# Token roots of the second half applied to the input, another load order, and taps shared 19 to 12, in the first projection of a two-block transformer kernel

## The chip, the cores and the metric

The kernel runs on one core of a Trainium2 chip, as one program. The metric is the device time in microseconds (us) of one execution; smaller is better. A core has four compute engines that matter here, each with its own queue of instructions in a fixed order: TensorE (PE in the rows; PEld is its weight load), VectorE (DVE), ScalarE (ACT) and GpSimd (POOL). SyncE (SP) and ACT issue DMAs. The queues meet only through semaphores.

## The reference, cut to what matters

Two transformer blocks follow each other on 1024 tokens of width 1024, all in float32. The change touches only the head of the first one:

```python
hn = rms_norm(h, mix_pre_g)             # h is x, the input
proj = hn @ w_in                        # 1024 x 1792
q, k, v, u = split(proj)                # 512, 128, 128 and 1024 columns
attn_out = sliding_window_attention(q, k, v, attn_sinks, rel_bias)
a, gate = split(u)                      # 512 and 512 columns
h = a * sigmoid(gate)
h = depthwise_conv(h, conv_dw) + conv_dw_b    # 31 taps, causal, 512 channels
```

`rms_norm` scales each token by its own number, the inverse root of the mean square of its row (the "token root"), and each column by a gain. The token root commutes with the product by `w_in`, so it may be put on before it or behind it.

## The kernel before, in words

**Products.** A float32 product is done as three passes: each operand is cut into a high part (`WH` of the weights, `AH` of the rows) and a low part (`WL`, `AL`), and `mm3` adds high by high, high by low and low by high (L512 to L514). ACT makes the high parts (`send_to`, L472, for weights; `x_turned_hi`, L1061, for the input), DVE the low parts in this stage (`low_by_dve_to`, L478; `x_turned_lo`, L1067). The weights come in chunks of 128x1024: 0 to 7 are the eight column groups of `u`, 8 to 13 are k, v, q0 to q3 and 14 onwards belong to the attention over `mem`. Five slots hold them in turn, and two landing buffers. SP issues the load of a chunk once DVE has made the low part of the chunk two before it.

**The first projection** (`mixer1_pe`, `mixer1_act`, `mixer1_dve`, `mixer1_pool`). A unit is 24 matmuls of 128x512: one column group `i` (0 gate, 1 value) of channel group `c`, for one half `th` of the tokens, held in one of the eight banks of `P`. The input comes turned (`xt`, features across partitions), so `AH` and `AL` are made from it at once, without the token root. The rows of `x` come a second time, unturned, in eight pieces of 128 tokens; ACT squares and sums them (`x_square`, L1046), DVE adds epsilon (`x_root`, L1051), POOL takes the inverse root (L587), PE turns it (`token_roots_pe`, L1089) and DVE copies it as a row (`token_roots_dve`, L1095). Behind each unit DVE multiplies the product by the token roots: `gate` (L1389) into `SG`, `values` (L1395) in place, `rooted` (L1395) in place for k, v and q. ACT puts the sigmoid on `SG`, and `glu` (L1404, L1408) multiplies both into `hp`, the input of the convolution.

**The convolution** is done on three engines beside the products. DVE has all 31 taps of channel groups 1 and 3 (`split_tap`: `even`, `odd`, `sum` and a few joining steps, of 128x512 each; `rows` is L1224) and the first `SHARED` = 16 taps of group 2 (`whole`, L1203 and L1206, 128x1024 each). Group 0 and the other 15 taps of group 2 go to ACT and POOL: ACT multiplies (`some_products`, L1281), POOL adds (`pool_taps`, L1293). Two product buffers lie between them, so ACT is at most two ahead. How many taps stand between two other steps is written out by hand: `some_taps(n)` on DVE and `some_products(n)` on ACT.

**What follows.** `kv_copy` on ACT takes k, v and q out of PSUM; PE turns v (L1154) behind q0 once both halves of `v1t` are there, and ACT copies the result (L1364). Then comes `swa_pe`, `swa_act`, `swa_dve`, `swa_pool`: 32 steps of sliding-window attention. A step is scores on PE (L1569), bias, sink and negated maximum on DVE (`maxima`, L1774), the exponential on ACT (L1692), the division on POOL (L1840), turning on PE (L1580), a copy (L1683), values on PE (L1594). ACT's first exponential waits for a sink column which POOL writes (L1834) behind its last tap of group 2.

## Time and profile before

| | us |
|---|---|
| median of 3 runs | 2318.41 |
| lowest and highest | 2317.93, 2319.03 |
| the profiled execution's own time | 2316.59 |
| its span in the trace | 2314.8 |
| PE busy | 2268.0 (98% of the span) |
| DVE, ACT, POOL busy | 1363.7, 1038.2, 1018.3 |

Over the whole span PE is busy nearly all the time. The page's 40 slices of 58 us each show the exceptions: PE's digit is 8 in the first, 9 and 7 in the second and third and again 7 in the fourth slice, and 9 in nearly all the others. The clock granted to PE is shown in tenths: 9 throughout but for one 8 in the fourth slice. All that the change touches lies in these first 200 us, so the whole argument is made there. Times in the rows are counted from the span's start.

### The profile page before, as it was taken

The page shows a single profiled execution, that of the slowest core. Times are in us where ns is not written, and L with a number is a line of the kernel's source. Part 1 is how long each engine was busy: PE and PEld are TensorE (multiplying, and loading weights), DVE is VectorE, ACT ScalarE, POOL GpSimd, SP SyncE. Part 2 cuts the span into 40 slices and gives each one's busy share as a digit, 9 for nine tenths or more (in the row PEclk, how much of TensorE's full clock was granted, in tenths as well). Part 3 has the DMA queues.
Part 4 walks back from the last instruction along what each step waited for, and adds up shares of the span by engine and source line. Part 5 has one row for each costly group of instructions (what it writes and reads, how often), then busy time and mean ns, then how long its engine had stood idle before and what let it go on. Part 6 is the DMA issues. An engine that isn't in the chain of part 4 may idle for free.

```text
span 2314.8 us, 30725 instructions
## 1 busy us (share of the span) xinstructions
PE 2268.0 (98%) x11474; PEld 1895.0 (82%) x11474; DVE 1363.7 (59%) x2166; ACT 1038.2 (45%) x2060; POOL 1018.3 (44%) x873
## 2 busy tenths in 40 slices
PE   8977999999999999999999999999999999999998
PEld 7866788888888888888998878888888888888887
DVE  5897524955354576777543776153594544447776
ACT  6566734532323244446635765134453323334543
POOL 2777624388787800023112022121348878770003
PEclk9998999999999999999999999999999999999999
DMA  6121224233333368664102001243223323336855
GB/s 212 46 64 65 65 91 129 90 119 107 98 117 106 119 223 272 220 233 131 35 10 72 20 6 46 64 164 119 96 60 119 119 87 121 105 126 245 288 208 200
DMA packets 218980, 278.48 MB, mean 120 GB/s; under 512 B 16396, under 2 KB 142988, under 8 KB 215760
## 3 DMA queue, kind: packets, MB, share of 16 engines
q1 hardware_dynamic: 198912, 212.74, 29.1%
q10 hardware_dynamic: 19920, 63.78, 7.0%
q8 instruction: 91, 1.49, 0.3%
q14 instruction: 57, 0.47, 0.1%
HBM read 208.30 MB, written 68.17 MB: 119 GB/s over the span
## 4 chain that ended last, share of the span: by engine, by line
PE 86%; DVE 5%; ACT 3%; POOL 3%; DMA 1%; issue 1%; SPq 0%; ACTq 0%; POOLq 0%; DVEq 0%
PE P L512 25%; PE P L514 25%; PE P L513 25%; PE P L3208 3%; POOL acc L1293 2%; PE P L3227 2%; PE P L3243 2%; PE P L3165 1%; PE P L524 1%; DVE P L1206 1%; PE P L1569 1%; DVE wl L478 1%; DVE P L1241 1%; DMA x<-in_x_dram 1%; ACT wh L472 1%
## 5 line engine op out<-in xcount | busy, mean ns | idle before, releaser
L512 PE MATMUL P<-ah,wh 128*128 128x512 f32 x1120 | 439.7, 393 | 4.0 <-ACT v L1364 2.2
L514 PE MATMUL P<-ah,wl 128*128 128x512 f32 x1120 | 436.8, 390 | 0.0
L513 PE MATMUL P<-al,wh 128*128 128x512 f32 x1120 | 436.6, 390 | 0.0
L512 PE MATMUL P<-wh,ah 128*128 128x512 f32 (+2 forms) x1128 | 426.0, 378 | 0.0
L514 PE MATMUL P<-wh,al 128*128 128x512 f32 (+2 forms) x1128 | 423.3, 375 | 0.0
L513 PE MATMUL P<-wl,ah 128*128 128x512 f32 (+2 forms) x1128 | 422.9, 375 | 0.0
L594 POOL TENSOR_TENSOR stats<-stats,epsc 128x1 f32<-128x1 f32 x70 | 27.8, 397 | 632.8 <-ACT xn L2054 420.9
L512 PEld LDWEIGHTS P<-ah,wh 128*128 128x128 f32 x1120 | 211.1, 188 | 47.7 <-ACT v L1364 2.7
L514 PEld LDWEIGHTS P<-ah,wl 128*128 128x128 f32 x1120 | 210.8, 188 | 44.2
L513 PEld LDWEIGHTS P<-al,wh 128*128 128x128 f32 x1120 | 211.0, 188 | 43.0
L514 PEld LDWEIGHTS P<-wh,al 128*128 128x128 f32 x1128 | 212.2, 188 | 36.9
L512 PEld LDWEIGHTS P<-wh,ah 128*128 128x128 f32 x1128 | 212.3, 188 | 36.6 <-issue 0.3
L513 PEld LDWEIGHTS P<-wl,ah 128*128 128x128 f32 x1128 | 212.4, 188 | 36.0
L3009 POOL TENSOR_TENSOR wl<-ws,wh 128x512 fp32r<-128x512 f32 x154 | 204.2, 1348 | 3.1
L3009 POOL TENSOR_TENSOR wl<-stage,wh 128x512 fp32r<-128x512 f32 x128 | 181.7, 1436 | 48.4 <-DVE al L542 33.0
L478 POOL TENSOR_TENSOR wl<-stage,wh 128x1024 fp32r<-128x1024 f32 (+3 forms) x42 | 96.8, 2309 | 217.8 <-ACT wh L472 216.8
L2539 ACT ACTIVATE wh<-ws 128x512 fp32r<-128x512 f32 x160 | 96.5, 627 | 194.3 <-POOL ws L3002 188.7
L1293 POOL TENSOR_TENSOR acc<-acc,tap_product 128x512 f32<-128x512 f32 (+1 forms) x75 | 121.2, 1616 | 33.5 <-ACT tap_product L1281 24.1
L2692 ACT ACTIVATE ah<-rf 128x512 fp32r<-128x512 f32 x154 | 95.7, 621 | 67.1 <-DMA rf<-ff_rows 61.8
L2900 DVE TENSOR_TENSOR al<-rf,ah 128x512 fp32r<-128x512 f32 x154 | 105.3, 684 | 19.2 <-ACT ah L2692 19.2
L587 POOL TENSOR_TENSOR stats<-stats,nhalf 128x1 f32<-128x1 f32 (+2 forms) x100 | 72.9, 729 | 70.2 <-DVE stats L1051 34.2
L472 ACT ACTIVATE wh<-stage 128x1024 fp32r<-128x1024 f32 (+3 forms) x67 | 67.6, 1013 | 77.9 <-PE P L514 51.2
(389 smaller groups left out, 4427.0 us busy)
## 6 DMA issues: line engine op xcount, KB each, us to landing
rf<-ff_rows SPq DMA_DIRECT2D x154, 256.0 KB, 5.3
stage<-in_w_down_dram SPq DMA_DIRECT2D x110, 256.0 KB, 3.9
ff_rows<-sb ACTq DMA_DIRECT2D x22, 1024.0 KB, 5.0
stage<-in_w_gu_dram SPq DMA_DIRECT2D x44, 512.0 KB, 5.2
stage<-in_w_gate_dram SPq DMA_DIRECT2D x22, 512.0 KB, 4.2
stage<-in_w_up_dram SPq DMA_DIRECT2D x22, 512.0 KB, 5.2
ff_rows<-uo ACTq DMA_DIRECT2D x22, 512.0 KB, 3.0
stage<-in_w_down_dram SPq DMA_DIRECT2D x22, 512.0 KB, 5.8
```

The lines of the kernel that those rows point to most:

```text
L472: e.activation(WH[n % RING][:, 0:plan[n][0]], stage[place(n)][:, 0:plan[n][0]], ACT.Copy).then_inc(*wh.up(n))
L478: port.e.tensor_tensor(WL[n % RING][:, 0:w], stage[place(n)][:, 0:w], WH[n % RING][:, 0:w].bitcast(F32), ALU.subtract).then_inc(*sig.up(n))
L512: e.matmul(out, lh, rh, start=start, stop=False, skip_group_check=onto)
L513: e.matmul(out, lh, rl, start=False, stop=False, skip_group_check=onto)
L514: return e.matmul(out, ll, rh, start=False, stop=stop, skip_group_check=onto)
L587: PL.e.tensor_tensor(r, v, nhalf[:, 0:n], ALU.pow).then_inc(*rs.up(key))
L1293: PL.e.tensor_tensor(acc[:, c, a:b], acc[:, c, a:b], tap_products[k % 2][:, 0:b - a], ALU.add).then_inc(*pt.up((c, a, w)))
L2539: AC.e.activation(hi, src, ACT.Copy).then_inc(*wh.up((self.name, (m, op))))
L2692: AC.e.activation(self.rows_place(u)[0], RF[b][:, :], ACT.Copy).then_inc(*ah.up((self.name, "split", u)))
L2900: DV.e.tensor_tensor(lo, RF[self.row_buffer(u)[0]][:, :], hi.bitcast(F32), ALU.subtract).then_inc(*al.up((self.name, "split", u)))
L3009: PL.e.tensor_tensor(lo, src, hi.bitcast(F32), ALU.subtract).then_inc(*wl.up((self.name, (m, op))))
L3208: ins = e.matmul(P[:, p[w // size], 0:n], self.q(h, i), part, start=y == 0, stop=y == len(keys) - 1)
```

## The change

**Token roots.** For the second half of the tokens (`th` = 1) `xt` itself is multiplied by the token roots on DVE (`x_rooted`), before the high and low parts are made from it. Behind the products of that half nothing multiplies any more: ACT takes the sigmoid straight out of PSUM, `glu` and `kv_copy` wait for PE instead of for DVE. The first half is as before.

**Load order.** The rows of tokens 512 to 1023 are read first (`ROW_ORDER`), two of them right behind the first weight chunks. Their squares stand between the input's high parts on ACT, and their roots are taken before those of the first half. The identity is loaded by SP, behind the first half of `xt`. PE begins with 12 matmuls on a zeroed tile in place of 24 transposes of the identity. `fed_unit` takes a unit's rows one by one as they come, for the first unit and for the first one of the second half.

**Taps.** `SHARED` is 19 instead of 16; the counts in `some_taps` and `some_products` are written anew (a `whole` tap counts 1.8); POOL clears `kp1` ahead of its taps instead of between group 0 and 2; in the KVQ loop there is one root multiplication per name, and the last low part (chunk 16) is left to the attention. The attention's `maxima` loop may take taps that are left over. Banks are dealt out anew: the roots and taps use banks 6 and 7.

```diff
-        for t in range(8):
-            row(t)
+    ROW_ORDER = (4, 5, 6, 7, 0, 1, 2, 3)
...
+    def x_rooted(k):
+        DV.wait_ge(l_xt2[k // 4], (k - k % 4, 1))
+        DV.wait_ge(ev, ("x_roots", 1))
+        DV.e.tensor_tensor(xt[:, k, 512:1024], xt[:, k, 512:1024], roots[:, 512:1024], ALU.mult).then_inc(*tk.up(("x", k)))
...
     def mixer1_pe():
         e = PE.e
-        PE.wait_ge(l_const, "ident")
-        for _ in range(24):
-            e.transpose(P[:, 7, 0:128], ident[:, :], ident[:, :])
-        first_unit()
+        PE.wait_ge(zf, "warm")
+        for _ in range(12):
+            e.matmul(P[:, 7, 0:128], causal[:, :], causal[:, :], start=True, stop=True)
+        fed_unit(0, 0, 0)
         u_unit(0, 1, 0)
+        token_roots_pe(1)
         u_unit(1, 0, 0)
         u_unit(1, 1, 0)
+        fed_unit(1, 0, 1)
         token_roots_pe(0)
-        u_unit(1, 0, 1)
-        token_roots_pe(1)
         u_unit(1, 1, 1)
...
-    SHARED = 16
+    SHARED = 19
...
         def gate(c, th):
-            AC.wait_ge(ev, ("gate", c, th))
+            if th:
+                AC.wait_ge(mm, (("u", c), 0, 1))
+                src = P[:, u_bank(c, 0, 1), :]
...
         for c in range(2, 4):
-            for th in range(2):
-                gate(c, th)
-                low_by_dve_to(2 * c + 2 + th)
-                some_taps(5)
-                values(c, th)
-                glu(c, th)
-                some_taps(5)
+            some_taps(9)
+            gate(c)
+            low_by_dve_to(2 * c + 2)
+            some_taps(5)
+            values(c)
+            glu(c, 0)
+            some_taps(12)
+            glu(c, 1)
+            low_by_dve_to(2 * c + 3)
             add_taps(c)
         low_by_dve_to(first["kvq"])
         for i, name in enumerate(KVQ):
-            for th in range(2):
-                rooted(KVQ_BANKS[name][th], th, (name, th), mm, (name, 0, th))
-                some_taps(6)
-                if th == 0:
-                    low_by_dve_to(first["kvq"] + i + 3)
+            rooted(KVQ_BANKS[name][0], (name, 0), mm, (name, 0, 0))
+            some_taps(7)
+            low_by_dve_to(first["kvq"] + min(i, 4) + 3)
+            some_taps(7)
...
-        some_taps(len(taps))
         for i in range(N1 + 4):
             if i < N1:
                 maxima(i)
+            if i < 8:
+                some_taps(2 if i < 7 else 2 * len(taps))
```

Where the instructions stand now is shown at three places on DVE. First, near the start, what DVE does once the low part of weight chunk 1 (`wl1_57`) is made. Before:

```order
L478 TENSOR_TENSOR wl1_57<-stage1_50,wh1_52 128x1024 [waits act_weight_hi]
L1067 SCALAR_TENSOR_TENSOR al_69<-xt_120,gx_81,ah_68 128x512 [waits act_rows_hi] x4
L478 TENSOR_TENSOR wl2_58<-stage0_49,wh2_53 128x1024 [waits act_weight_hi]
L1067 SCALAR_TENSOR_TENSOR al_69<-xt_120,gx_81,ah_68 128x512 [waits act_rows_hi] x4
L478 TENSOR_TENSOR wl3_59<-stage1_50,wh3_54 128x1024 [waits act_weight_hi]
```

and now, up to the chunk 3:

```order
L479 TENSOR_TENSOR wl1_57<-stage1_50,wh1_52 128x1024 [waits act_weight_hi]
L479 TENSOR_TENSOR wl2_58<-stage0_49,wh2_53 128x1024 [waits act_weight_hi]
L1058 TENSOR_SCALAR stats_78<-stats_78 128x4 [waits act_squares]
L1107 COPY token_roots_138<-P 128x512 [waits pe_transposes]
L1063 TENSOR_TENSOR xt_120<-xt_120,token_roots_138 128x512 [waits dve_evacuated,l_xt2_0]
L1063 TENSOR_TENSOR xt_120<-xt_120,token_roots_138 128x512
L1079 SCALAR_TENSOR_TENSOR al_69<-xt_120,gx_81,ah_68 128x512 [waits act_rows_hi]
L1063 TENSOR_TENSOR xt_120<-xt_120,token_roots_138 128x512
L1079 SCALAR_TENSOR_TENSOR al_69<-xt_120,gx_81,ah_68 128x512 [waits act_rows_hi]
L1063 TENSOR_TENSOR xt_120<-xt_120,token_roots_138 128x512
L1079 SCALAR_TENSOR_TENSOR al_69<-xt_120,gx_81,ah_68 128x512 [waits act_rows_hi]
L479 TENSOR_TENSOR wl3_59<-stage1_50,wh3_54 128x1024 [waits act_weight_hi]
```

The roots of one half (L1058, L1107) have moved ahead of the low parts of the second half, and each of those has a multiplication (L1063) before it.

Second, on DVE at k and v: L1395 (L1429 now) is the multiplication by the token roots, L1206 (L1227) a `whole` tap of group 2. Before:

```order
L1395 TENSOR_TENSOR P<-P,token_roots_138 128x512 [waits pe_products]
L1206 SCALAR_TENSOR_TENSOR P<-hp_124,cwt_134,P 128x1024 [waits dve_taps] x6
L478 TENSOR_TENSOR wl0_56<-stage0_49,wh0_51 128x1024 [waits act_weight_hi]
L478 TENSOR_TENSOR wl1_57<-stage1_50,wh1_52 128x1024 [waits act_weight_hi]
L1395 TENSOR_TENSOR P<-P,token_roots_138 128x512 [waits pe_products]
L1206 SCALAR_TENSOR_TENSOR P<-hp_124,cwt_134,P 128x1024 [waits dve_taps] x6
L1395 TENSOR_TENSOR P<-P,token_roots_138 128x512 [waits pe_products]
```

and now, with the root of v (first half) as the last row:

```order
L1429 TENSOR_TENSOR P<-P,token_roots_138 128x512 [waits pe_products]
L1227 SCALAR_TENSOR_TENSOR P<-hp_124,cwt_134,P 128x1024 [waits dve_taps] x4
L479 TENSOR_TENSOR wl0_56<-stage0_49,wh0_51 128x1024 [waits act_weight_hi]
L479 TENSOR_TENSOR wl1_57<-stage1_50,wh1_52 128x1024 [waits act_weight_hi]
L1227 SCALAR_TENSOR_TENSOR P<-hp_124,cwt_134,P 128x1024 [waits dve_taps] x4
L1429 TENSOR_TENSOR P<-P,token_roots_138 128x512 [waits pe_products]
```

One of three multiplications is gone here, and two `whole` taps fewer stand between the root of k and both chunk 10 and the root of v.

Third, on DVE at the seam to the attention: L1245 (L1266 now) is the last tap of group 3, L1774 (L1807) the first `maxima`. Before:

```order
L1241 SCALAR_TENSOR_TENSOR P<-hp_124,tap_sums_135,P 128x512 [waits dve_taps]
L1245 TENSOR_TENSOR acc_125<-P,acc_125 128x512 [waits dve_taps]
L478 TENSOR_TENSOR wl1_57<-stage0_49,wh1_52 128x1024 [waits act_weight_hi]
L1395 TENSOR_TENSOR P<-P,token_roots_138 128x512 [waits pe_products]
L1774 ISA s1_0_127,stats_78<-P,b1_126,nsink_76 128x128 [waits dve_small,pe_transposes,act_negated_biases,pe_scores]
```

and now:

```order
L1262 SCALAR_TENSOR_TENSOR P<-hp_124,tap_sums_135,P 128x512 [waits dve_taps]
L1266 TENSOR_TENSOR acc_125<-P,acc_125 128x512 [waits dve_taps]
L1429 TENSOR_TENSOR P<-P,token_roots_138 128x512 [waits pe_products]
L1807 ISA s1_0_127,stats_78<-P,b1_126,nsink_76 128x128 [waits dve_small,pe_transposes,act_negated_biases,pe_scores]
```

The low part of chunk 16 (`wl1_57`) has left this place, and no tap stands behind the first `maxima` in either kernel.

## Rows read from the trace of the kernel before

**Rows 1.** The page, part 1: busy us, share of the span, instructions

```profile
PE 2268.0 (98%) x11474; PEld 1895.0 (82%) x11474; DVE 1363.7 (59%) x2166; ACT 1038.2 (45%) x2060; POOL 1018.3 (44%) x873
```

**Rows 2.** Busy time by stretch: length, PE, PEld, DVE, ACT, POOL, clock, DMA, GB/s

```profile
10.00:20.00 10.00, 10.00 (x46) 8.65 (x44) 8.37 (x11) 7.55 (x11) 0.00 (x0) 1.00 1.04 324
...
120.00:130.00 10.00, 8.74 (x39) 6.96 (x38) 9.89 (x8) 5.24 (x9) 6.84 (x5) 1.00 0.47 170
130.00:140.00 10.00, 5.04 (x23) 3.84 (x21) 9.72 (x11) 5.36 (x9) 7.56 (x6) 0.97 0.15 40
140.00:150.00 10.00, 6.19 (x20) 5.26 (x21) 10.00 (x14) 6.13 (x9) 8.46 (x6) 0.52 0.18 52
...
180.00:190.00 10.00, 3.69 (x21) 3.03 (x19) 9.97 (x15) 6.41 (x7) 9.03 (x5) 0.85 0.00 0
```

**Rows 3.** PE in order of time: start, us, instruction, [idle before it <- releaser]

```profile
143.81 1.94 PE L1154 MATMUL P<-ident,v1t 128*128 128x128 f32 x8 [8.77 <-ACT v1t L1349]
...
191.96 2.08 PE L1569 MATMUL P<-kp,q 128*128 128x128 f32 x8 [8.27 <-DVE stats L1774]
197.73 0.66 PE L1580 MATMUL P<-ident,s 128*128 128x128 f32 x2 [3.70 <-POOL s L1840]
```

**Rows 4.** DVE by line, 50.8 to 191.3 us: busy, mean ns | idle before

```profile
L478 DVE TENSOR_TENSOR wl<-stage,wh 128x1024 fp32r<-128x1024 f32 x12 | 21.3, 1785 | 10.3 <-ACT wh L472 10.3
...
L1206 DVE SCALAR_TENSOR_TENSOR P<-hp,cwt,P 128x1024 f32<-128x1024 f32 x14 | 18.0, 1287 | 0.4
L1395 DVE TENSOR_TENSOR P<-P,token_roots 128x512 f32<-128x512 f32 x17 | 11.7, 686 | 0.0
```

**Rows 5.** DVE in order of time

```profile
35.49 0.68 DVE L1095 COPY token_roots<-P 128x512 f32<-128x512 f32 x1
...
50.81 0.75 DVE L1211 TENSOR_SCALAR P<-hp,cwt 128x512 f32<-128x512 f32 x1
...
176.41 3.08 DVE L478 TENSOR_TENSOR wl<-stage,wh 128x1024 fp32r<-128x1024 f32 x1
...
188.57 2.19 DVE L478 TENSOR_TENSOR wl<-stage,wh 128x1024 fp32r<-128x1024 f32 x1
190.69 0.69 DVE L1395 TENSOR_TENSOR P<-P,token_roots 128x512 f32<-128x512 f32 x1
191.29 0.34 DVE L1774 CUSTOM_DVE_ANT_0 s<-P,b,nsink 128x128 f32<-128x128 f32 x1
```

**Rows 6.** ACT in order of time

```profile
34.23 1.06 ACT L1046 ACTIVATE x<-x 128x1024 f32<-128x1024 f32 x1 [0.17 <-DMA x<-in_x_dram]
...
143.07 0.60 ACT L1349 ACTIVATE v1t<-P 128x512 f32<-128x512 f32 x1 [2.38 <-DVE P L1395]
...
185.17 1.05 ACT L472 ACTIVATE wh<-stage 128x1024 fp32r<-128x1024 f32 x1
...
195.81 0.40 ACT L1692 ACTIVATE s<-s,stats 128x129 f32<-128x129 f32 x1 [2.77 <-POOL s L1834]
```

**Rows 7.** POOL by line, 41 to 195.6 us: busy, mean ns | idle before

```profile
L1293 POOL TENSOR_TENSOR acc<-acc,tap_product 128x512 f32<-128x512 f32 x60 | 83.5, 1391 | 29.8 <-ACT tap_product L1281 22.2
L1293 POOL TENSOR_TENSOR acc<-acc,tap_product 128x1024 f32<-128x1024 f32 x15 | 37.7, 2514 | 3.8 <-ACT tap_product L1281 2.0
L1482 POOL MEMSET kp<- 64x1024 f32 x4 | 3.8, 950 | 0.3
```

**Rows 8.** POOL in order of time: an inverse root, and the first tap additions

```profile
30.43 1.03 POOL L587 TENSOR_TENSOR stats<-stats,nhalf 128x4 f32<-128x4 f32 x1 [29.99 <-DVE stats L1051]
...
41.23 19.36 POOL L1293 TENSOR_TENSOR acc<-acc,tap_product 128x512 f32<-128x512 f32 x13 [4.55 <-ACT tap_product L1281]
```

**Rows 9.** PE in order of time, at the start

```profile
7.23 5.38 PE L1127 MATMUL P<-ident 128*128 128x128 f32 x24 [7.23 <-DMA ident<-in_c_ident_dram]
...
18.18 0.39 PE L512 MATMUL P<-ah,wh 128*128 128x512 f32 x1
...
34.28 0.39 PE L514 MATMUL P<-ah,wl 128*128 128x512 f32 x1
```

More of the change, by code:

```diff
@@ L319, in build @@
     l_xt = [landing(f"l_xt{i}") for i in range(8)]
+    l_xt2 = [landing(f"l_xt2_{i}") for i in range(2)]
     l_w0 = landing("l_w0")
@@ L1031, in input_loads @@
         e.dma_start(cwt[:, :, :], I["conv_taps"]).then_inc(*l_misc.up("taps"))
         e.dma_start(sinks[:, :], I["attn_sinks"].partition_broadcast(128)).then_inc(*l_misc.up("all"))
-        for t in range(8):
-            row(t)
+        for x in range(4, 8):
+            row(x)
     def mixer1_loads():
@@ L1111, in first_unit, with u_freed @@
-    def first_unit():
-        b, W, w = u_bank(0, 0, 0), WH[0], WL[0]
-        claim(b, ev, ("gate", 0, 0))
+    KVQ_BANKS = {"k": (4, 5), "v": (0, 1), "q0": (2, 3), "q1": (4, 5), "q2": (0, 1), "q3": (2, 3)}
+    TAP_BANKS = (6, 7)
+    def u_freed(c, i, th):
+        if i:
+            return ev, ("u", c, th)
+        return (gl, ("u", c, 1)) if th else (ev, ("gate", c, 0))
+    def u_unit(c, i, th):
+        columns_group(("u", c), i, th, first["u"] + 2 * c + i, u_bank(c, i, th), u_freed(c, i, th), [("x", 7, th)])
@@ L1251, in some_taps @@
         while taps and n > 0:
-            split_tap(*taps.pop(0))
-            n -= 1
+            op = taps.pop(0)
+            split_tap(*op)
+            n -= 1.8 if op[0] == "whole" else 1
     PRODUCTS = [(0, a, a + 512, w) for a in (0, 512) for w in range(TAPS)]
```

194 lines of the change are left out of this document (106 added, 88 removed).

## The prediction, as it was put on record

> **What bounds the kernel now.** I read the page's shares first: PE is busy 98% of the span [rows 1], so time can only be won where PE stands still or runs at half clock. The busy time by stretches says where: PE does 10.00 of 10 us in the first stretches, then 8.74, 5.04 and 6.19 between 120 and 150 us and 3.69 between 180 and 190, and the granted clock falls to 0.52 between 140 and 150 [rows 2]. That is its lower level, 1.2 in place of 2.4 GHz, after 8.77 us of standing. Everywhere there DVE shows 9.7 to 10.0 of 10 us.
>
> PE in order of time names the waits [rows 3]. It waits 8.77 us for `v1t`, which ACT copies at 143.07 after a wait for DVE's root multiplication [rows 6]. It waits 8.27 us for the first `maxima` of the attention, then 3.70 us for POOL. The seam to the attention has three chains that end close together. DVE goes from tap to tap without a pause and reaches `maxima` at 191.29 [rows 5]; POOL adds its last tap of group 2 and then frees the sink column; ACT starts the first exponential at 195.81, released by POOL [rows 6]. From there on the steps follow one another as data come, so I take it that what the exponential at 195.81 gains is what the kernel gains. The bound between 50 and 190 us is thus DVE, with ACT and POOL behind it.
>
> **The start.** Before, the first tap of DVE stands at 50.81 [rows 5]. The change must have made the second half's input by then, through a serial chain: rows landed, squares, root, PE turn, copy, eight multiplications and eight low parts, then the same for the first half's roots.
> - Landing. SP now issues two row pieces behind chunk 1, then chunk 2, two more pieces, half of `xt`, chunk 3, the other half. Counted from the start, 5.8 MB lie up to the fourth piece. The DMA moves 324 GB/s between 10 and 20 us with nearly full engines [rows 2]; at 0.32 to 0.36 MB per us, with a start near 2 us, the fourth piece lands near 19 us. Its square costs 1.06 plus the sum's readout, some 1.3, so the last of the four ends near 20.8.
> - Root: 1.03 on POOL [rows 8], a turn of some 0.6 on PE, a copy of 0.68 on DVE [rows 5]: 23.4. PE arrives at its turn near 20.8 and so loses about 1.3, which is no loss of the end while DVE is the bound.
> - Eight multiplications and eight low parts at some 0.6 and 0.65 from start to start and one low part of a chunk, 1.2: 11.5, to 34.9. The multiplication has no row of its own. Its nearest are the multiplication by roots in PSUM, 686 ns [rows 4], and as a bound above, with POOL in the way, twice that; POOL is idle here, so I take the first.
> - ACT's four squares of the first half stand behind its last high part: 34.3 + 4 x 1.3 = 39.4. Root, turn, copy again: the copy starts at 41.4, where it started at 35.49 before [rows 5]. This is the price of the new order: 5.9 us.
> - From that copy to the first tap it was 15.3, of which 5.1 was a wait for chunk 4's high part. Now it is six steps (5.1), a wait for ACT's sigmoid of (1, 1), which stands behind four products, until 49.8, `glu` and a low part: the first tap at 52.3. So **1.5 us later**, since most of the delay falls into a wait that was there.
>
> The warm-up ends earlier: the 24 transposes filled 7.23 to 12.6, behind the identity's landing [rows 9]. The first unit now starts near 7.2 and is fed by DVE's low parts until about 15, the second starts near 15.4 against 18.18 [rows 9]. These 2.8 us are PE's and are given back at the turn of the roots and at chunk 3. I count nothing.
>
> **DVE from the first tap to `maxima`.** Before: 191.29 - 50.81 = 140.5 [rows 5].
> - Gone: three gates, three values, six roots of k, v and q, 12 steps at 0.60 from start to start (190.69 to 191.29 [rows 5]), 7.2; behind the three values, `glu` no longer waits 0.2 for its operand, 0.6. Together -7.8.
> - The last low part (chunk 16) goes into the fourth attention step: -2.1 (188.57 to 190.69 [rows 5]). There it costs 1.2 at a place where DVE waits for PE; if that cover is gone, 1.2 comes back.
> - The waits for high parts: 10.3 us in this stretch [rows 4]. Five of some 2 us make nearly all of it: gate, then at once the low part, with ACT's sigmoid and copy between. Two of the four gate places vanish, as the low parts 7 and 9 now stand behind 12 taps; two stay, 3.4. The fifth, at chunk 14, goes since ACT has a product less to do there. A new one appears: at chunk 10 ACT comes from eight products, a table load and four copies of k, which puts its high part some 3 us later than DVE asks. 10.3 - 6.4 = -3.9. Bounds: 0 to 5 for the new one.
> - Added: three whole taps at 1.3 [rows 4]: +3.9.
>
> 140.5 - 7.8 - 2.1 - 3.9 + 3.9 = 130.6; from 52.3 that is 182.9 for `maxima`, **8.4 us earlier**. Notice that taps and multiplications nearly cancel: the gain on DVE comes from waits and from the low part that leaves.
>
> The low parts L478 have a mean of 1785 ns [rows 4], and 3.08 us and 2.19 beside POOL's wide additions [rows 5]; I took 2.1 for the four that will stand beside wide additions. The Trainium skill (SBUF — State Buffer, Who interferes with whom) says that a VectorE instruction with two SBUF inputs and a GpSimd instruction that reads SBUF exclude each other for a whole instruction. The long rows agree with it. By that rule alone and the mean addition, each would cost 1.2 plus half of 2.5, 2.45, and the sum would be 1.4 us worse.
>
> **POOL and ACT.** POOL's first addition moves from 41.23 [rows 8] to about 47.2, behind the first `glu`. Its work is then 60 narrow additions, 83.5 us, and 12 instead of 15 wide ones at 2.514 [rows 7], 30.2: 113.7. The clearing of `kp1`, 3.8 [rows 7], is done before it, when POOL has nothing else. Idle before additions was 33.6 us [rows 7], mostly waits for ACT, which itself waited for DVE. Laid out with the new counts, ACT leaves it idle 5 at the gate of group 2, 3 at that of group 3, 5 at k, some 4 in the second half, and the small pauses of 0.05 between additions and of 0.4 behind each break add 6: 23. End: 47.2 + 113.7 + 23 = 184, against 195.5. It then stands one or two us behind DVE. ACT has, behind DVE's last root at 182.9, a copy of q3, a high part of 1.05 [rows 6], the second copy: 185.4. So the first exponential comes at **185.4, 10.4 us earlier than 195.81**.
>
> PE gets there in time. A unit takes 5.4 us: 71 matmuls lie between 18.18 and 34.28, 0.227 each [rows 9]. Laid end to end from 15.4, with waits of about 1 at chunk 5, 3 at chunk 7 and 8 at v (below), q3 ends at about 182. Its wait at `maxima` shrinks from 8.3 to about 2, that for POOL stays near 4.
>
> **v1t.** ACT's copy of the second half of v no longer waits for DVE, but it stands behind four products per copy and so at POOL's pace. I get 144 to 146 for it, where it was 143.07 [rows 6]. So PE's 8.77 us hardly shrink, and the half clock behind it, near 2.5 us, stays too. It costs nothing as long as DVE ends later than PE, which by my count it does by one or two us only.
>
> **Taps into the attention.** This part does nothing. All 52 + 19 + 52 taps are issued before the first `maxima` (front part, third place), the list is empty in the loop. Price: 0.
>
> **Sum.** 2316.59 of the profiled execution - 10.4 = 2306.2. The median of the three runs lies 1.8 above that execution, so in the median 2308.0.
>
> **Rivals.**
> - *All three keep up* (ACT's high part of chunk 10 in time, v1t early, the chain of roots as early as before): the three of the new wait and the 1.5 of the start come back: 10.4 + 4.5 = 15, 2303.5. For it: ACT is busy only 4 to 6 of 10 us in most stretches [rows 2]. Against: its products are paced by POOL, which is at 7 to 9.
> - *The roots come late.* Each us by which the fourth row piece or the last squares are late comes whole, once the wait for chunk 4 is used up, which by my count it is. With 4 to 8 us more, the gain is 3 to 6: 2314. For it: SP's queue holds chunk 2 and everything behind it until DVE has made the low part of chunk 0. Against: the DMA has full engines in this stretch in either kernel.
> - *POOL stays the end.* If ACT starves POOL for 33 us as before instead of 23, the sink column comes at 194 and the gain is 1.5: 2316.9, no change.
> - *Slower.* PE as the bound: each half of the chain makes PE wait (roots, chunk 3, roots again, chunks 5 and 7, v1t, half clock). If the second half's low parts come over 13 us late, PE ends the first projection behind 196 and everything follows: it decides at a first-half copy of the roots later than about 53 instead of 41.4; price one to one, at 4 us beyond it 2322. Against: 12 us is more than all four squares and landings together.
>
> **How the numbers follow.** A measurement of this kernel can tell about 0.2% from no change, 4.6 us. My forecast (gain of 7 to 13) has 0.55, all keep up 0.15, late roots 0.17 (a third of it still over 4.6), POOL the end 0.06, slower 0.07. So faster 0.76, same 0.17, slower 0.07. The range takes the forecast, all of the first rival but its tail, and late roots down to a gain of 3: 2302.5 to 2315.5.
>
> **What would show it.** The first tap near 52, `maxima` near 183, the first exponential near 185, the last wide addition near 184; PE's wait for v1t still of 5 to 9 us with the clock at its lower level behind it; DVE waiting some 3 us for ACT at chunk 10; no tap behind the first `maxima`; from the attention on, the same spacing of steps as before. I am wrong if the first tap comes later than 56, if PE has no pause before the attention, or if the steps behind 185 are spaced otherwise.

## The result and the profile after

The changed kernel takes 2301.77 us in the median of four runs (2300.96 to 2302.09), the kernel before 2318.17 (2316.61 to 2319.03). The ratio is 0.9929 with a 95% interval of 0.9912 to 0.9947: faster by 16.4 us, where 10.4 were forecast, and just below the range of 2302.5 to 2315.5. The profiled executions are 2302.09 and 2316.59 us with spans of 2300.3 and 2314.8, so the two traces differ by 14.5 us.

Part 1 of the page of the changed kernel answers to [rows 1]:

```profile
PE 2267.3 (99%) x11474; PEld 1891.8 (82%) x11474; DVE 1358.0 (59%) x2164; ACT 1034.7 (45%) x2057; POOL 1011.5 (44%) x870
```

PE's busy time differs by 0.7 us; the other 13.8 us of the 14.5 are time in which it stood. Where it stands now is told by PE in order of time, the lines that answer to [rows 3] (start, duration, instruction, idle before it and its releaser):

```profile
22.39 0.62 PE L1101 MATMUL P<-ident,stats 128*128 128x128 f32 x4 [1.28 <-POOL stats L588]
...
142.26 1.94 PE L1175 MATMUL P<-ident,v1t 128*128 128x128 f32 x8 [4.22 <-ACT v1t L1383]
158.15 0.50 PE L513 MATMUL P<-ah,wh 128*128 128x512 f32 x1 [2.64 <-ACT v L1398]
...
181.65 1.05 PE L1602 MATMUL P<-kp,q 128*128 128x128 f32 x8
182.98 1.25 PE L1602 MATMUL P<-kp,q 128*128 128x128 f32 x8 [0.28 <-DVE stats L1807]
184.88 0.41 PE L1613 MATMUL P<-ident,s 128*128 128x128 f32 x2 [0.65 <-POOL s L1874]
```

The 8.77 us before `v1t` have become 4.22, PE waits 2.64 us for ACT's copies of v at 158.15 (2.23 before), and the waits of 8.27 and 3.70 at the first attention steps 0.28 and 0.65: PE comes to the attention just when it is wanted.

DVE in order of time, against [rows 5]: the first half's roots, the first tap, three low parts, the last root and the first `maxima`.

```profile
41.48 0.69 DVE L1107 COPY token_roots<-P 128x512 f32<-128x512 f32 x1 [1.93 <-PE P L1101]
...
52.47 0.74 DVE L1232 TENSOR_SCALAR P<-hp,cwt 128x512 f32<-128x512 f32 x1
...
149.21 2.44 DVE L479 TENSOR_TENSOR wl<-stage,wh 128x1024 fp32r<-128x1024 f32 x1 [1.04 <-ACT wh L473]
...
161.96 1.21 DVE L479 TENSOR_TENSOR wl<-stage,wh 128x1024 fp32r<-128x1024 f32 x1
...
172.51 1.67 DVE L479 TENSOR_TENSOR wl<-stage,wh 128x1024 fp32r<-128x1024 f32 x1
...
178.12 0.69 DVE L1429 TENSOR_TENSOR P<-P,token_roots 128x512 f32<-128x512 f32 x1
182.29 0.35 DVE L1807 CUSTOM_DVE_ANT_0 s<-P,b,nsink 128x128 f32<-128x128 f32 x1 [3.48 <-PE P L1602]
```

The start is as forecast to 0.2 us. Then DVE is ready at 178.7 and waits 3.48 us for PE: the forecast had it at 182.9 and as the engine that others wait for.

DVE by line from 50 us to the attention (busy, mean ns, idle before), in the kernel before and in the changed one. The first pair answers to [rows 4]; `hp<-hp` is the step `rows`.

```profile
L478 DVE TENSOR_TENSOR wl<-stage,wh 128x1024 fp32r<-128x1024 f32 x11 | 19.2, 1748 | 10.3 <-ACT wh L472 10.3
L1224 DVE TENSOR_TENSOR hp<-hp 128x527 f32<-128x527 f32 x2 | 4.2, 2106 | 0.1
```

```profile
L479 DVE TENSOR_TENSOR wl<-stage,wh 128x1024 fp32r<-128x1024 f32 x12 | 18.5, 1550 | 7.2 <-ACT wh L473 7.2
L1245 DVE TENSOR_TENSOR hp<-hp 128x527 f32<-128x527 f32 x2 | 1.9, 974 | 0.1
```

One of the twelve in the changed kernel (1.74 us, at 50.81) stands ahead of the first tap, so behind it eleven take 16.8 us where eleven took 19.2. The same instructions became 2.4 us shorter, and `rows` 2.3.

POOL by line and the first exponential on ACT, against [rows 7] and [rows 6]:

```profile
L1315 POOL TENSOR_TENSOR acc<-acc,tap_product 128x512 f32<-128x512 f32 x60 | 83.1, 1385 | 20.5 <-ACT tap_product L1303 12.6
L1315 POOL TENSOR_TENSOR acc<-acc,tap_product 128x1024 f32<-128x1024 f32 x12 | 30.5, 2540 | 3.1 <-ACT tap_product L1303 1.5 <-DVE P L1242 0.2
```

```profile
182.96 0.41 ACT L1725 ACTIVATE s<-s,stats 128x129 f32<-128x129 f32 x1 [0.51 <-DVE stats L1807]
```

The first exponential stands 12.85 us earlier than in [rows 6] and is released by DVE, which PE released. Last, the stretches of 10 us (length, PE, PEld, DVE, ACT, POOL, granted clock, DMA share, GB/s) against [rows 2]:

```profile
140.00:150.00 10.00, 7.74 (x33) 6.71 (x34) 8.96 (x14) 7.00 (x10) 9.11 (x7) 0.83 0.16 45
...
180.00:190.00 10.00, 9.07 (x57) 6.92 (x56) 6.35 (x33) 7.12 (x30) 6.88 (x14) 1.00 0.65 214
```

The clock fell less behind `v1t` (0.83 for 0.52), fell again behind the wait for v (0.93 and 0.90 in the next two stretches), and at the attention it does not fall to its lower level, where the kernel before shows:

```profile
190.00:200.00 10.00, 4.34 (x15) 3.61 (x16) 4.05 (x21) 5.31 (x19) 8.11 (x12) 0.50 0.32 110
```

### The profile page after: what moved, and what is told of

It is laid out like the page before. It is cut to its first block, busy times and chain, and to the rows that moved or that the text cites. A ratio compares the mean times of both kernels' runs of the same rounds, so it can differ in the third digit from the quotient of the medians.

```text
span 2300.3 us, 30705 instructions
## 1 busy us (share of the span) xinstructions
PE 2267.3 (99%) x11474; PEld 1891.8 (82%) x11474; DVE 1358.0 (59%) x2164; ACT 1034.7 (45%) x2057; POOL 1011.5 (44%) x870
## 4 chain that ended last, share of the span: by engine, by line
PE 88%; DVE 3%; POOL 3%; ACT 3%; issue 1%; DMA 1%; SPq 0%; ACTq 0%; POOLq 0%; DVEq 0%
PE P L513 26%; PE P L515 26%; PE P L514 26%; PE P L3242 3%; POOL acc L1315 2%; PE P L3261 2%; PE P L3277 2%; PE P L3199 1%; PE P L525 1%; PE P L1602 1%; DVE P L1242 0%; DVE P L1235 0%; ACT wh L473 0%; PE P L809 0%; PE P L1627 0%
## 5 line engine op out<-in xcount | busy, mean ns | idle before, releaser
L3043 POOL TENSOR_TENSOR wl<-stage,wh 128x512 fp32r<-128x512 f32 x128 | 181.5, 1434 | 48.4 <-DVE al L543 33.0
L2573 ACT ACTIVATE wh<-ws 128x512 fp32r<-128x512 f32 x160 | 96.5, 627 | 194.0 <-POOL ws L3036 188.8
L1315 POOL TENSOR_TENSOR acc<-acc,tap_product 128x512 f32<-128x512 f32 (+1 forms) x72 | 113.6, 1578 | 23.6 <-ACT tap_product L1303 14.1
```

Source lines behind the costliest of these rows:

```text
L1315: PL.e.tensor_tensor(acc[:, c, a:b], acc[:, c, a:b], tap_products[k % 2][:, 0:b - a], ALU.add).then_inc(*pt.up((c, a, w)))
L2573: AC.e.activation(hi, src, ACT.Copy).then_inc(*wh.up((self.name, (m, op))))
L3043: PL.e.tensor_tensor(lo, src, hi.bitcast(F32), ALU.subtract).then_inc(*wl.up((self.name, (m, op))))
```

## The experiments

All were timed beside the kernel before, except the two with POOL's additions cut, of which there is one execution each. The medians in the table come from several chips: beside the changed kernel the kernel before took 2318.2 us, beside the variants 2317.2 to 2317.5. So a distance of medians between the changed kernel and a variant is uncertain by about 1 us, and each trace is of one execution. Four moments of the seam are read from each trace: the start of the first `maxima` (or, where DVE waited for PE, when DVE was ready), the end of POOL's last addition, the first exponential, and the distance from that exponential to PE's scores of step 6 (steps are counted from 0; this is the third 256-wide group), which shows PE's pace in the first steps.

| kernel | DVE ready | POOL's last | first exp. | exp. to step 6 | median us |
|---|---|---|---|---|---|
| before | 191.3 | 195.5 | 195.8 | 6.79 | 2318.2 |
| changed | 178.7 | 181.5 | 183.0 | 5.37 | 2301.8 |
| 19 taps alone | 194.0 | 188.6 | 194.7 | 7.22 | 2315.8 |
| 19 taps, clearing and low part moved | 192.7 | 188.3 | 193.4 | 6.32 | 2314.5 |
| before, PE kept busy | 191.6 | 195.8 | 196.2 | 5.36 | 2315.6 |
| changed, roots behind | 183.6 | 184.5 | 184.8 | 5.37 | 2304.0 |
| changed, 16 taps | 176.9 | 189.3 | 189.6 | 7.86 | 2310.7 |
| changed, clearing late | 181.4 | 184.2 | 187.0 | 5.37 | 2305.6 |
| changed, low part of chunk 16 back | 182.3 | 181.3 | 183.0 | 6.95 | 2303.6 |

### Roots behind the projection again

```diff
         for k in range(4):
-            x_rooted(k)
...
-            AC.wait_ge(tk, ("x", k))
+            AC.wait_ge(l_xt2[k // 4], (k - k % 4, 1))
...
+            gate(c, 1)
...
+            values(c, 1)
```

> The changed kernel with one part undone: the second half's token roots are again put on behind the products, by DVE (14 multiplications of 128x512 back: four gates, four values, six for k, v, q), and the eight multiplications of the input are gone; load order, tap counts and all else stay. Theory (the seam to the attention is set by three chains that end within 4 us of each other: DVE free at 178.7, POOL's last addition at 181.5, PE's last q product at 181.9): 14 x 0.6 + 0.8 = 9.2 us more on DVE behind the first tap, about 4.8 less before it, so DVE is free near 183, the first exponential comes at 184 to 187 instead of 182.96, and the time is 1.5 to 4.5 us above the changed kernel: 2303 to 2306. Rival (the roots in advance carry the gain by themselves): the whole 9 us and more come back, 2311 or above.

2304.0 us (2303.99 to 2305.33), ratio 0.9945 [0.993, 0.996]: within what was expected. The multiplication in advance is worth 2 to 3 us of 16 (1.9 by the spans, 2302.2 and 2300.3; 3.2 if each median is taken against the kernel before beside it). Without it the start is only 1.8 us faster where 4.8 were expected, first tap at 50.65, and DVE reaches `maxima` 4.9 us later, at 183.6; its last root had waited 0.63 us for PE. Behind the first tap DVE took 6.7 us more, not 9.2: part of that is that the low parts and `rows` became 2.3 us shorter again (their rows are shown two sections on).

### 16 shared taps in the changed kernel, and 19 in the kernel before

```diff
-    SHARED = 19
+    SHARED = 16
```

> The changed kernel with SHARED = 16 again: three whole taps (1.3 us each) back from DVE to ACT and POOL (2.5 us each); all else stays. Theory of the three chains: POOL's last addition moves from 181.5 to about 189, DVE has 3.9 less and is no bound, the first exponential comes near 190, and since PE then stands for over 4 us before the attention its clock falls to the lower level for the first steps, 1.3 more: 8 to 9 us slower than the changed kernel, 2309.5 to 2311. Rival (DVE is the bound, as in the kernel before): equal or up to 2 us faster.

2310.71 us (2310.09 to 2311.49), 0.9972 [0.9962, 0.9982]. Nine us of the sixteen hang on the three taps: POOL ends its additions at 189.3 and holds the first exponential for 6.7 us, and PE, which stands 7.37 us for it, then does the first steps at half clock (7.86 for 5.37), the other 2.5.

> The kernel before with SHARED = 19 alone. Theory of the chains: DVE gets 3.9 us and reaches the first maxima near 195 instead of 191.3, POOL is done near 188 instead of 195.5, the last copy of q comes at about 195.8 and the first exponential near 196.5 instead of 195.8: no change, 2318 to 2319.5. Rival (POOL, which released the first exponential in the kernel before, is the bound by itself): 4 to 7 us faster, 2311 to 2314.

2315.78 us (2313.91 to 2317.18), 0.9993 [0.9983, 1.0002]. The same three taps, given to the kernel before, change nothing that can be told from zero. POOL now ends at 188.6, but DVE comes to `maxima` at 194.04, and the exponential is only 1.1 us earlier: the expectation of DVE as the bound holds; the time is 2.2 us below its range, and DVE came 1 us earlier than expected (its last low part took 1.21 us in place of 2.19, as POOL had ended). The taps pay only where DVE has been freed; nearly half of the gain comes only with both edits and belongs to neither alone.

### The seam's other moves, in the old order

```diff
-    SHARED = 16
+    SHARED = 19
...
-                    low_by_dve_to(first["kvq"] + i + 3)
+                    low_by_dve_to(first["kvq"] + min(i, 4) + 3)
...
-        pool_taps(0)
-        after(PL, "u0")
-        PL.wait_ge(pt, (0, 512, TAPS - 1))
+        PL.wait_ge(al, ("x", 7, 1))
+        PL.wait_ge(rs, ("x", 1))
...
+        pool_taps(0)
```

> The kernel before with three of the change's edits and none of its new order: 19 shared taps, the clearing of kp1 ahead of POOL's first addition, and chunk 16's low part moved into the attention. Input loads, roots behind the projection for both halves and VectorE's order of steps and low parts stay as before. Theory (the large rest of the gain, some 10 us, comes from where VectorE's steps stand against ACT's high parts and POOL's additions): the kernel with 19 taps alone had DVE at the first maxima at 194.0; the low part takes 1.2 off, POOL is done long before, PE has been done since 184, so first exponential 193 to 194, PE stands 8 us and loses its clock, time 2314.0 to 2316.0. Rival (POOL's clearing and the low part are what the 19 taps need, and the three edits together make most of the gain): first exponential at or before 188, time at or below 2309.

2314.48 us (2313.13 to 2315.37), 0.9988 [0.9979, 0.9997], first exponential 193.38. Against the kernel with roots behind, 2304.0, which has these three edits too, what is missing is the load order, PE's new start and the new order of steps on DVE and ACT: some 10 us, the largest piece of the change. DVE by line shows where it is, first this kernel's, then that with roots behind:

```profile
L478 DVE TENSOR_TENSOR wl<-stage,wh 128x1024 fp32r<-128x1024 f32 x11 | 21.8, 1991 | 7.6 <-ACT wh L472 7.6
L1224 DVE TENSOR_TENSOR hp<-hp 128x527 f32<-128x527 f32 x2 | 4.3, 2140 | 0.0
```

```profile
L479 DVE TENSOR_TENSOR wl<-stage,wh 128x1024 fp32r<-128x1024 f32 x12 | 16.6, 1391 | 7.9 <-ACT wh L473 7.9
L1241 DVE TENSOR_TENSOR hp<-hp 128x527 f32<-128x527 f32 x2 | 1.5, 732 | 0.1
```

In the first kernel eleven low parts and `rows` take 26.1 us; in the second one of the twelve (1.70) lies ahead of the first tap, and the other eleven and `rows` take 16.4. The first tap stands at 50.48 and 50.65. These 9.7 us are about all by which DVE is later (192.7 and 183.6); the waits for high parts, 7.6 and 7.9, hardly differ. They are the same instructions with the same operands. Moving POOL's clearing and chunk 16's low part alone had made the eleven low parts longer, 21.8 us in place of the 18.5 with 19 taps alone (19.2 in the kernel before).

### POOL's additions cut to eight columns

```diff
-                PL.e.tensor_tensor(acc[:, c, a:b], acc[:, c, a:b], tap_products[k % 2][:, 0:b - a], ALU.add).then_inc(
+                PL.e.tensor_tensor(acc[:, c, a:a + 8], acc[:, c, a:a + 8], tap_products[k % 2][:, 0:8], ALU.add).then_inc(
```

> The changed kernel, but POOL adds only the first eight columns of every tap product (the rest of the convolution's sum is left out, so the result is not the reference's). Disputed is what makes VectorE's twelve low parts of weights before the attention long: 18.5 us busy in the changed kernel where twelve at 1.21, the shortest, would be 14.5, and the rows step 1.19 and 0.75. Theory (they collide with POOL's additions): all low parts 1.2 to 1.3, both rows steps under 0.8, so 4.5 us less DVE time between the first tap and the last root at equal work; besides, ACT is no longer paced by POOL, its high parts come in time, and DVE's waits for them fall from 7 us to under 3. DVE's last root then stands at 167 to 171 in place of 178.12, v is copied early, PE's 4.2 us before v1t shrink to under 1, and PE sets the first maxima at 175 to 178; time 2294 to 2298. Rival (the length has another source, such as the DMA writing the stage): low parts keep a mean over 1.45, and the DVE's last root comes no earlier than 172.

> The kernel before with the same cut (POOL adds only eight columns of every tap product, the rest is left out, so the result is not the reference's). Theory (collisions with POOL): its twelve low parts fall from 21.3 us busy to 14.5, its two rows steps from 4.2 us to 1.5; that is 9.5 us of DVE time in the kernel before against 4.5 in the changed one, so about 5 us of what the change gained on DVE were fewer collisions, which the prediction did not have. With the waits for high parts mostly gone as well, the first maxima come at 173 to 178 by DVE, and PE, without its 8.8 us before v1t, sets them at 178 to 182; time 2300 to 2304. Rival: low parts keep a mean over 1.6, and the first maxima stay behind 181.

Each addition here covers 8 of its 512 or 1024 columns, and the rest of the convolution's sum is left out. The times are 2292.22 and 2300.72 us. DVE by line, the changed kernel and then the kernel before, each with the cut:

```profile
L479 DVE TENSOR_TENSOR wl<-stage,wh 128x1024 fp32r<-128x1024 f32 x12 | 14.6, 1220 | 3.6 <-ACT wh L473 3.6
L1245 DVE TENSOR_TENSOR hp<-hp 128x527 f32<-128x527 f32 x2 | 1.4, 710 | 0.1
```

```profile
L478 DVE TENSOR_TENSOR wl<-stage,wh 128x1024 fp32r<-128x1024 f32 x12 | 14.5, 1219 | 6.6 <-ACT wh L472 6.6
L1224 DVE TENSOR_TENSOR hp<-hp 128x527 f32<-128x527 f32 x2 | 1.4, 710 | 0.1
```

Every low part of this stretch takes 1.21 to 1.23 us, and all four `rows` steps 0.71, in either kernel. The rival, another source of their length, is out. In the kernel before POOL lengthened these steps by 8.6 us behind the first tap (19.2 - 13.4 and 4.2 - 1.4), and the last low part by 1.0 more; in the changed kernel by 3.9 (16.8 - 13.4 and 1.9 - 1.4). DVE's last root came at 168.86 and the first `maxima` of the kernel before at 176.74, both as expected. In the changed kernel PE kept up with that (first `maxima` at 169.46, expected 175 to 178), and so its time is 2 us below what was expected. The waits for high parts shrink less than expected, to 3.6 and 6.6.

POOL pays for the same collisions, which its averages hide. Taken one by one, most narrow additions of the changed kernel take 1.27 to 1.30 us and most wide ones 2.37 to 2.41; those that meet a low part or a `rows` step take up to 2.16 and 3.20. Together the long ones take 7.1 us more than as many of the usual length in the changed kernel, and 7.7 in the kernel before. The new order spared DVE 4.7 us of collisions and POOL hardly any.

This agrees with the sentence of the Trainium skill that the prediction used (SBUF — State Buffer, Who interferes with whom): the 128x512 taps, which write to PSUM and have one large input in SBUF, keep 0.74 to 0.75 us whatever POOL does, and only the steps with two inputs in SBUF grow.

### POOL's clearing between its two groups again

```diff
-        PL.wait_ge(al, ("x", 7, 1))
-        PL.wait_ge(rs, ("x", 0))
+        pool_taps(0)
+        after(PL, "u0")
+        PL.wait_ge(pt, (0, 512, TAPS - 1))
...
-        pool_taps(0)
```

> The changed kernel with POOL's four clearings of kp1 (3.9 us) back between its two groups of additions, where they stood before the change. Theory: POOL's last addition ended at 181.5, only 0.4 us ahead of the first maxima, so what is added on POOL shows nearly whole: end of the last addition 183.5 to 185.5 (its first addition is about as early as before, and part of the 3.9 falls into the 1.5 us in which it waited for ACT behind group 0), first exponential 184 to 186 in place of 182.96, time 2303.5 to 2306. Rival (PE or DVE alone sets the seam and POOL has reserve): first exponential 183.0, time 2301.8 to 2302.3.

2305.6 us (2305.56 to 2306.48), 0.9949 [0.9934, 0.9964]: the size is right, 3.8 us, the way is another one. POOL's last addition ends at 184.2 as expected, but the first exponential comes at 186.97, 1 us later than expected and 2.2 us behind POOL's sink column. PE in order of time shows who was late:

```profile
160.97 0.79 PE L513 MATMUL P<-ah,wh 128*128 128x512 f32 x1 [4.87 <-ACT v L1398]
...
185.66 1.05 PE L1602 MATMUL P<-kp,q 128*128 128x128 f32 x8
```

ACT's copies of `v` stand behind products that wait for POOL. They came 2.8 us later (160.34 for 157.52), PE stood 4.87 us for them in place of 2.64, and in the stretch behind, 160 to 170 us, its clock was granted at 0.66 for 0.90. So q3 ended 4 us later on PE. POOL's time acts through ACT's queue and PE as well as through its own end.

### The low part of chunk 16 ahead of the attention again

```diff
-            low_by_dve_to(first["kvq"] + min(i, 4) + 3)
+            low_by_dve_to(first["kvq"] + i + 3)
```

> The changed kernel with the low part of chunk 16 back on VectorE ahead of the attention, where it stood before the change. The prediction counted 2.1 us for its leaving. Theory: DVE has been ready since 178.7 and waits 3.5 us for PE there, so the low part fits into the wait and its leaving was worth nothing in this kernel: first maxima within 0.3 of 182.29, time 2301.5 to 2302.5. Rival (the prediction's count): first maxima 1.2 to 2.4 later, time 2303.0 to 2304.2.

2303.62 us (2302.16 to 2303.96), 0.9938 [0.9921, 0.9955]. The first `maxima` start at 182.30, the exponential at 182.95, both where they were, and yet it is 1.5 us slower by the spans. By place the theory was right, by time the rival, and both missed the reason. PE in order of time:

```profile
157.91 0.50 PE L513 MATMUL P<-ah,wh 128*128 128x512 f32 x1 [1.33 <-ACT v L1398]
...
179.81 1.05 PE L1602 MATMUL P<-kp,q 128*128 128x128 f32 x8
182.97 1.25 PE L1602 MATMUL P<-kp,q 128*128 128x128 f32 x8 [2.11 <-DVE stats L1807]
184.87 0.53 PE L1613 MATMUL P<-ident,s 128*128 128x128 f32 x2 [0.65 <-POOL s L1874]
185.20 1.92 PE L1602 MATMUL P<-kp,q 128*128 128x256 f32 x4
```

In this execution PE ended q3 1.8 us earlier, and nothing that was edited runs before that. Both kernels come out of the wait for v at nearly the same time, 157.91 and 158.15; but here PE had stood 1.33 us and its clock stayed at 1.00 between 160 and 170 us, while the changed kernel's fell to 0.90 behind 2.64 us, and its way from there to q3's end is 1.6 us longer. So this is a difference between executions. PE then found DVE at a low part of 2.16 us, which started late behind its high part and ran beside POOL. It stood 2.11 us, and then four 256-wide scores took 1.92 us, at half clock, for 1.03 in the changed kernel. Step 6 comes 6.95 us behind the exponential for 5.37: 1.6 us, which is the whole loss. A PE that came to q3's end at 181.65 would not have stood for this low part, which ended at 182.3; one of the four runs did take only 2302.16 us.

### PE kept busy at the seam of the kernel before

```diff
+            if i == 2:
+                PE.wait_ge(cp, ("q1", 1))
+                for _ in range(34):
+                    e.matmul(P[:, 5, 0:128], ident[:, :], ident[:, :], start=True, stop=True)
             if i < N1:
                 scores(i)
+            if i == 3:
+                for _ in range(16):
+                    e.matmul(P[:, 5, 0:128], ident[:, :], ident[:, :], start=True, stop=True)
```

> The kernel before with PE kept busy at the seam: 34 matmuls of the identity by itself (128x128) behind the second attention step's scores and 16 more before the first turn, written to a bank that nobody reads. Nothing else waits for them. Theory: the changed kernel's steps gain 1.4 us between the first exponential and the sixth maxima because PE's clock stays at 2.4 GHz there, while before it stood 8.3 us and ran those steps at 1.2 GHz; so this kernel has its first exponential at 195.8 as before, its sixth maxima 1.2 to 1.4 us earlier (200.8 instead of 202.12), and is 1.3 us faster: about 2316.9. Rival (the clock there is off the path, ACT sets those steps): no change within 0.3 us, and the 1.4 have another cause.

2315.55 us (2314.38 to 2316.18), 0.9991 [0.9982, 1.0001], beside 2317.23 for the kernel before; the time alone does not settle it. The trace does. Scores of step 4, the first of the 256-wide ones, in the kernel before, and in this one:

```profile
198.19 1.92 PE L1569 MATMUL P<-kp,q 128*128 128x256 f32 x4
```

```profile
193.71 3.74 PE L1657 MATMUL P<-ident 128*128 128x128 f32 x32
198.07 0.41 PE L1580 MATMUL P<-ident,s 128*128 128x128 f32 x2 [0.62 <-POOL s L1847]
198.32 1.03 PE L1569 MATMUL P<-kp,q 128*128 128x256 f32 x4
```

From the exponential to step 6 it takes 5.36 us for 6.79, the same as the changed kernel's 5.37. So 1.4 us of the change's gain are the clock that PE keeps across the seam. From the first exponential to the end of the span the execution takes 1.0 us less than the kernel before.

### ACT's copies of v earlier

The second half of v is copied after one product and v1 ahead of q0's first copy; then with 20 shared taps; then with twelve matmuls that keep PE busy besides.

```diff
+                if name == "q0" and th == 0:
+                    for g in range(2):
+                        AC.wait_ge(tp, ("v1", g))
...
-                some_products(4)
+                some_products({("v", 0): 1, ("v", 1): 7}.get((name, th), 4))
```

> The changed kernel with ACT's copies re-ordered: the second half of v is copied after one product in place of four, and v1's two copies stand ahead of q0's first copy (seven products follow in their place). PE's waits for v1t (4.2 us) and behind it (2.6 us) should shrink to 2 us or less together, and q3 end on PE at 176 to 179 in place of 181.65. Theory (at the seam PE, DVE and POOL end within 3 us, and a PE that is early stands and loses its clock): the first exponential is then set by POOL or DVE at 181.5 to 182.8, hardly earlier than 182.96, PE stands 2 to 4 us before it, its steps behind it run at the lower clock, and the time is 2301.8 to 2304, no better than the changed kernel. Rival (PE's end alone sets the seam): first exponential 179 to 180, time 2298 to 2299.5.

> The same with 20 shared taps: POOL has one wide addition less (2.6 us), VectorE one whole tap more (1.3 us). Theory: POOL's last addition 178.5 to 180, DVE's last root ends near 180, first exponential 180.3 to 181.5; PE stands before it and the first steps run at the lower clock, which costs 1.5 to 2 us as in the kernel with chunk 16's low part back; time 2300 to 2302.5. Rival (the clock costs nothing here): time 2299 to 2300.

> The kernel with the re-ordered copies and 20 shared taps, and on PE six 128x128 matmuls of the identity ahead of the third attention step's scores and six behind the fourth's, 0.23 us each, into a free PSUM bank; their results are not used. Theory (a PE that stands before the attention loses its clock): they hold the clock at its upper level, the sixth maxima come 1.3 to 2 us earlier against the first exponential than in the kernel without them, and the time is 1.0 to 2 us lower than there, 2298.8 to 2300.8, the best so far. Rival (what is lost behind the seam is not the clock): equal to the kernel without them or up to 1 us slower.

2304.07 (2303.62 to 2304.55), 2303.90 and 2304.72 us: none beats the changed kernel's 2301.77. The first is at the upper end of its expectation, the second 1.4 us above it, and the third, expected to be the best with 2298.8 to 2300.8, 3.9 above. With the earlier copies PE is busy 10.00 of 10 us in each stretch from 140 to 170 and starts the first scores at 171.46, 10.2 us earlier and at least 4.5 us earlier than expected. The first exponential stays at 183.07, near the expected 181.5 to 182.8. PE stands 2.54 and 6.05 us among the first scores, and step 6 comes 6.97 us behind the exponential. That DVE came to `maxima` only at 181.02, where it had been ready at 178.7, was not expected. Up to 161 us it runs level with the changed kernel; then one low part costs it 2.2.

```profile
161.96 1.21 DVE L479 TENSOR_TENSOR wl<-stage,wh 128x1024 fp32r<-128x1024 f32 x1
```

```profile
162.12 3.42 DVE L479 TENSOR_TENSOR wl<-stage,wh 128x1024 fp32r<-128x1024 f32 x1
```

The first is the changed kernel's, the second this one's. POOL next to them, in the same order:

```profile
162.94 18.60 POOL L1315 TENSOR_TENSOR acc<-acc,tap_product 128x1024 f32<-128x1024 f32 x7 [1.46 <-ACT tap_product L1303]
```

```profile
162.06 10.83 POOL L1315 TENSOR_TENSOR acc<-acc,tap_product 128x1024 f32<-128x1024 f32 x4 [0.43 <-ACT tap_product L1303]
```

In the changed kernel the low part starts in POOL's pause of 1.46 us; here POOL's next addition starts 0.06 us ahead of it and the low part waits it out. The addition behind that one, which meets the end of the low part, takes 3.20 us. With 20 taps POOL ends at 178.4, DVE comes at 181.92, 0.9 later, ACT's high part stands between that and the exponential at 183.36 (expected 180.3 to 181.5), and nothing is won. The twelve matmuls did no good. PE still stood 2.51 and 6.21 us; the six behind the fourth scores ran at half clock themselves (2.55 us, where the first six took 1.50) and put PE's next turn from 185.27 to 186.98. Behind them the clock was up again, and step 6 comes 6.90 us behind the exponential for 7.33, which the time does not show. The fifty of the kernel before filled nearly the whole stand; a number between was not tried.

## Why the prediction was off

**Right.** The chain of the start: roots copied at 41.48 (41.4), a wait of 3.29 us for ACT's sigmoid of (1, 1), the first tap at 52.47 (52.3). The copy came out to 0.1 us by errors that cancel: ACT's last four squares began 0.5 us late and ran at 1.04 us each in place of 1.3, and the way from them to the copy was 2.4 us for 2.0. No tap behind the first `maxima`. POOL: first addition at 47.30 (47.2), 113.6 us of additions (113.7), idle 20.7 us behind the first for 23, end 181.5 (184). DVE's waits for high parts behind the first tap: 1.65 + 2.64 + 1.06 + 0.56 + 1.04 = 6.95 us for the 6.4 left. That is luck in part: the two gates cost 4.3 us for 3.4, the new one at chunk 10 is 1.06, not 3, and the last two, at chunks 12 and 13, were not counted.

**Right by luck.** q3's end on PE, 181.7 (182). PE waited 4.22 us for `v1t`, not the 5 to 9 forecast, whose copy on ACT came at 141.53 and not at 144 to 146; in return it waited 2.64 us for ACT's copies of v and 1.46 ahead of the matmuls at 87.09, and lost its clock behind both waits at v. The late roots, POOL as the end and the slower kernel did not occur. Of *all three keep up* two parts came in part, chunk 10's high part and `v1t`, and its time, 2303.5, is the nearest; but the roots were as late as forecast, and what freed DVE is not in it.

**Wrong in size: DVE from the first tap to `maxima`.** The sum gave 130.6 us; it was 178.7 - 52.47 = 126.3. The term that failed is one the sum held at zero: it carried the length of the low parts over from the kernel before ("I took 2.1 for the four that will stand beside wide additions") and had no line for `rows`. Both became shorter, by 2.4 and 2.3 us; less the 0.5 us by which the waits were larger, that makes the difference: 140.5 - 7.8 - 2.1 + 3.9, less 3.4 of waits, 2.4 and 2.3, is 126.4. The runs without POOL's additions show that all of this length is POOL's. The prediction cited the rule that says so, and used it only to price how much worse four low parts might be; it did not ask where each would fall. The run with earlier copies shows what a place is worth: 1.21 or 3.42 us for the same step.

**Wrong in who is last: the seam.** "It costs nothing as long as DVE ends later than PE" was tied to a margin of "one or two us only", and DVE ended 3 us ahead of PE. With DVE at 178.7 and POOL's sink column done at 182.1, PE's q3, whose `maxima` are ready at 182.6, set the first exponential: 182.96 for 185.4. These are 2.4 of the 6.2 us missed. But PE's half clock and its wait for `v1t` were hardly worth more: the kernel with earlier copies took them away and got nothing. POOL's sink column, at 182.1, left room for 0.8 us, and DVE came only at 181.0 there, with ACT's copies and a high part behind it.

**Wrong by omission: the clock at the attention.** "I take it that what the exponential at 195.81 gains is what the kernel gains" had no term for [rows 3]'s 8.27 and 3.70 us of standing, behind which the first steps ran at half clock. The first exponential gained 12.85 us and the span 14.5; 1.4 of that difference is the clock, as the kernel with PE kept busy shows. The text named this as a sign of being wrong ("if the steps behind 185 are spaced otherwise"), and it was. The rest of the 1.7 (14.5 - 12.85) is not assigned.

**The offset.** The 1.8 us between the profiled execution and the median were carried over. In the changed kernel the profiled execution is the slowest of the four, 0.3 above the median, so 2.1 us of the miss are the spread of single runs. 2.4 + 1.7 + 2.1 is the 6.2 us between forecast and median. Without this 2.1 the time would have come out within the stated range; the steps above had failed all the same.

**What the parts are worth.** They hang together. By the medians, each against the kernel before on its own chip, 19 taps alone give 1.5 us, with the clearing and the low part moved 2.9, with the new order of loads and steps 13.2, with the roots in advance 16.4. Taken from the other end, the three taps are 9. The 9 us by which the new order frees DVE are shorter collisions with POOL; which of the moved steps does it was not tried.

## What to carry to other kernels

Where two engines lengthen each other's steps, price a step by where it falls beside the other engine, not by its mean in the old schedule, and count the pauses of the other engine as places. Where three engines end within a few us of each other at a seam, an edit to one is worth only the distance to the next, so price the edits in pairs. And a wait of the engine with the clock can cost twice, its own length and the steps behind it at half clock, as the 7.37 us with 16 taps did (2.5 us more).

## What the runs showed of the hardware

- A 128x1024 low part with two inputs in SBUF takes 1.21 to 1.23 us alone and up to 3.42 beside POOL's additions (with the earlier copies of v); the 128x527 step 0.71 alone and up to 2.88 (with 19 taps alone). Taps of 128x512 that write to PSUM keep 0.74 to 0.75 us beside the same additions.
- POOL's additions lengthen too: 128x512 ones from 1.30 us to up to 2.16, 128x1024 ones from 2.40 to up to 3.20 in the changed kernel. Their averages, 1385 and 2540 ns there and 1391 and 2514 in the kernel before [rows 7], hide it, as only 11 of 72 and 12 of 75 additions are long.
- PE's granted clock stayed at 1.00 over the whole seam where PE stood 0.28 and 0.65 us, and the next matmuls ran at the lower level after it had stood 2.11 us in the kernel with the low part back; 128x256 scores took 1.92 us for four there and 1.03 at the upper level. The length of a single wait did not decide it: in the changed kernel with POOL's additions cut PE stood 0.72 and 2.02 us at the same place, and its clock stayed at 1.00:

```profile
173.41 0.41 PE L1613 MATMUL P<-ident,s 128*128 128x128 f32 x2 [2.02 <-POOL s L1874]
173.66 1.03 PE L1602 MATMUL P<-kp,q 128*128 128x256 f32 x4
```

- Square on ACT over 128x1024, 1.3 us apart in the estimate with its readout, ran at a pitch of 1.04 us in the changed kernel: four rows in 4.2 us, 34.80 to 38.96.
